# A transformer layer on eight cores: tiles turned by DMA instead of TensorE in the merged part, and another order at the start

**Trace summary.** The page is one execution under the profiler, slowest core; times in us unless marked ns, Lnnn a source line. Parts: engine busy times, 40 slices in busy tenths (PEclk is TensorE's granted clock), DMA queues, the critical chain, the costliest instruction groups (busy, mean ns, idle before and its releaser), DMA issues.

```text
span 1304.6 us, 24755 instructions; the slowest of 8 cores (1297.7 to 1304.6 us)
## 1 busy us (share of the span) xinstructions
PE 1168.6 (90%) x8327; PEld 636.2 (49%) x8327; DVE 663.6 (51%) x1085; ACT 612.0 (47%) x1261; POOL 484.1 (37%) x414
## 2 busy tenths in 40 slices
PE   1799898999799988866899998889999989999997
PEld 0344444455577776653345544444444434444443
DVE  4577564567588888864479996721111111111111
ACT  3366255664699988864456675721111111111111
POOL 0332234443588899973034452201111220000022
PEclk9899999999899999988999999989999999999999
DMA  8987334321200000049221406235752114443011
GB/s 171 192 151 123 45 80 84 66 59 49 34 2 3 2 3 2 3 60 236 60 61 38 97 1 98 38 60 98 126 99 49 65 49 81 78 70 63 17 49 64
DMA packets 54821, 88.98 MB, mean 68 GB/s; under 512 B 23688, under 2 KB 35220, under 8 KB 54700
## 3 DMA queue, kind: packets, MB, share of 16 engines
q0 software_dynamic: 22864, 45.13, 22.2%
q1 hardware_dynamic: 31836, 42.28, 12.0%
HBM read 112.91 MB, written 8.59 MB: 93 GB/s over the span
## 4 chain that ended last, share of the span: by engine, by line
PE 72%; DVE 6%; issue 6%; ACT 5%; POOL 5%; DMA 4%; SPq 1%; POOLq 0%; DVEq 0%; ACTq 0%
PE pb L716 20%; PE pb L728 12%; PE pb L892 7%; PE pb L753 4%; PE pb L775 4%; PE pb L798 3%; PE pb L841 3%; PE pb L1055 2%; PE pb L953 2%; DMA arena<-arena 2%; PE pb L454 2%; PE pb L968 2%; POOL arena L1658 2%; PE pb L1059 2%; PE pb L739 1%
## 5 line engine op out<-in xcount | busy, mean ns | idle before, releaser
L716 PE MATMUL pb<-arena 128*128 128x512 bf16 x1216 | 264.5, 381 | 5.2 <-DVE arena L631 3.5
L716 PEld LDWEIGHTS pb<-arena 128*128 128x128 bf16 x1216 | 119.3, 98 | 150.3 <-issue 8.4
L1396 DVE TENSOR_TENSOR arena<-pb,arena 128x512 bf16<-128x512 f32 x88 | 57.3, 686 | 244.4 <-ACT arena L1148 244.3
L1148 ACT ACTIVATE arena<-pb 128x512 bf16<-128x512 f32 x88 | 48.4, 594 | 230.0 <-PE pb L716 216.5
L728 PE MATMUL pb<-arena 128*128 128x512 bf16 x704 | 152.3, 379 | 0.0
L1264 ACT CAST arena<-pb 128x512 bf16<-128x512 f32 x224 | 124.2, 603 | 15.0 <-PE pb L1059 10.8
L1644 POOL DMA_DIRECT2D arena<-w_gu x40 | 21.5, 538 | 279.0 <-PE pb L716 207.8
L728 PEld LDWEIGHTS pb<-arena 128*128 128x128 bf16 x704 | 68.9, 98 | 83.1
L1055 PE MATMUL pb<-arena 128*128 128x128 bf16 x896 | 86.7, 219 | 23.3 <-DVE arena L1513 18.4
L671 POOL TENSOR_TENSOR arena<-arena 128x1024 f32<-128x1024 f32 x16 | 37.5, 2344 | 151.3 <-DVE arena L631 151.3
L1513 DVE TENSOR_TENSOR arena<-pb,arena 128x256 bf16<-128x256 f32 x192 | 78.5, 420 | 22.4 <-PE pb L1055 20.1
(11 more groups left out here) (214 smaller groups left out, 2300.3 us busy)
## 6 DMA issues: line engine op xcount, KB each, us to landing
arena<-w_gu POOLq DMA_DIRECT2D x44, 512.0 KB, 5.2
arena<-x SPq DMA_DIRECT2D x32, 512.0 KB, 6.8
out<-arena SPq DMA_DIRECT2D x16, 512.0 KB, 2.6
arena<-arena SPq DMA_DIRECT2D x24, 256.4 KB, 3.8
arena<-w_inr POOLq DMA_DIRECT2D x4, 1024.0 KB, 13.5
arena<-w_ckv POOLq DMA_DIRECT2D x4, 1024.0 KB, 12.6
arena<-w_dn POOLq DMA_DIRECT2D x7, 512.0 KB, 7.7
arena<-w_cqt POOLq DMA_DIRECT2D x1, 2048.0 KB, 33.0
```

The costliest lines, as they stand in the source:

```text
L716: ins = pe.matmul(out=bank(B + 2 * a_ + nn), lhsT=w_[:, c, a_, :], rhs=h3T[:, c, CS[tg * 2 + nn]], start=c == 0, stop=c == 7)
L1396: dve.tensor_tensor(out=aT[(h // 2) % NFF][:, CS[h % 2]], in0=src, in1=sg[h % 2], op=ALU.mult).then_inc(f_at, 1)
```

**Timings so far.**

| what | before |
|---|---|
| time, median of 3 runs | 1308.38 us |
| profiled execution, its own time | 1306.14 us |
| its span, slowest core | 1304.6 us |
| TensorE busy in the span | 1168.6 us (90%) |
| VectorE, ScalarE, GpSimd busy | 663.6, 612.0, 484.1 us |
| from 0 to 36 us: TensorE busy, DMA share, GB/s | 4.51 us, 0.87, 178 |
| from 36 to 60 us: the same | 18.99 us, 0.89, 185 |
| from 740 to 760 us (merged part): TensorE, VectorE, ScalarE busy | 20.00, 18.24, 12.76 us |
| DMA transpose of one 128x1024 tile in the front, issue to landing, least, median, most | 3.0, 3.6, 12.1 us |

**Reference program.**

```python
h = _rms_norm(x, g_mix_pre[l])
proj = h @ w_in[l]
aq, ak, av, dqkv, dgate, dalpha, dbeta = jnp.split(proj, IN_SPLITS, axis=-1)
aq = _rope(aq.reshape(b, s, ATTN_HEADS, ATTN_HEAD_DIM), positions)
...
mix = jnp.concatenate([attn_o, dn_o], axis=-1) @ w_out[l]
x = x + _rms_norm(mix, g_mix_post[l])
c = _memory_cross_attention(_rms_norm(x, g_cross_pre[l]), _rms_norm(mem, g_mem[l]),
                            w_cq[l], w_ckv[l], w_co[l])
x = x + _rms_norm(c, g_cross_post[l])
f = _swiglu(_rms_norm(x, g_ffn_pre[l]), w_gate_up[l], w_down[l])
x = x + _rms_norm(f, g_ffn_post[l])
```

**Modification.** In the merged part the 48 turns leave TensorE and VectorE and become DMA transposes that the SyncE queue issues, each kind with a semaphore for even and one for odd tiles. The cross product of a tile comes one beat later (25 beats in all), the output projections alternate between two PSUM pairs, and the fill products are placed anew. The weight loads for the network, four in beat 10 and three in beat 17, become single ones: four in beats 10 to 13, and five (two of the three cut in half) in beats 17, 19, 21, 23 and 24. In the front the first two tiles are turned by TensorE, they are normalised ahead of the rotary tables, the loads of x tiles 2 and 3 wait for the projection weights, small loads are moved, and the attention masks have a semaphore of their own.

```diff
+        NPT = 2
+        FRONT = [("ht", t, 0) for t in range(NPT)]
...
-                if kind == "a":
-                    pe.wait_ge(d_ht, 16 * (t + 1))
+                if kind == "ht":
+                    pe.wait_ge(n_h, t + 1)
+                    for c in range(8):
+                        ins = pe.transpose(out=f_bank(*x)[:, c, :], in_=hbn[t % 3][:, TS[c]], identity=identb)
+                    ins.then_inc(h_p, 1)
+                elif kind == "a":
+                    if t < NPT:
+                        pe.wait_ge(h_v, t + 1)
+                    else:
+                        pe.wait_ge(d_ht, 16 * (t + 1 - NPT))
...
-                        pe.wait_ge(d_gdn, 32)
+                        pe.wait_ge(d_cbd, 16)
...
         def act_front(act):
+            for t in range(2):
+                act_norm(act, t)
+            act.wait_ge(d_snk, 16)
+            act.activation(out=sink, in_=sink, func=AF.Exp).then_inc(at_k, 1)
             act.wait_ge(r_v, 8)
             act.activation(out=rtab[:, :, 1, 0:32], in_=rr, func=AF.Sin)
...
+            for t in range(NPT):
+                dve_norm(dve, t)
+                dve.wait_ge(h_p, t + 1)
+                dve.tensor_copy(out=hT_at(t), in_=f_bank("ht", t, 0)).then_inc(h_v, 1)
             dve.tensor_scalar(out=ang, in0=ang, scalar1=PI / 2, scalar2=None, op0=ALU.add).then_inc(r_v, 1)
             dve_angle(dve, 9, True)
             dve.memset(vtokA[:, :, :, 64:65], 1.0)
-            for t in range(2):
-                dve_norm(dve, t)
...
-            for t in range(2, 20):
-                if t >= 3:
-                    u = t - 3
-                    sp.wait_ge(n_h, u + 1)
-                    if u:
-                        sp.wait_ge(d_ht, 16 * u)
-                    sp.dma_start_transpose(out=hT_at(u), in_=hbn[u % 3]).then_inc(d_ht, 16)
-                if t >= 18:
-                    continue
+            def turn(u):
+                if u < NPT:
+                    return
+                sp.wait_ge(n_h, u + 1)
+                if u > NPT:
+                    sp.wait_ge(d_ht, 16 * (u - NPT))
+                sp.dma_start_transpose(out=hT_at(u), in_=hbn[u % 3]).then_inc(d_ht, 16)
+
+            for t in range(2, 18):
+                if t < 4:
+                    turn(t - 2)
+                    sp.wait_ge(d_wq[t - 2], 16)
+                else:
+                    sp.wait_ge(n_h, t - 3)
                 sp.dma_start(out=xbn[t % 4], in_=x_d[TS[t], :] if t < 16 else mem_d[TS[t - 16], :]).then_inc(d_x[t % 4], 16)
                 if t == 3:
-                    sp.dma_start(out=cbd, in_=cst_dn).then_inc(d_gdn, 16)
+                    sp.dma_start(out=cbd, in_=cst_dn).then_inc(d_cbd, 16)
+                if t >= 4:
+                    turn(t - 2)
+                if t == 6:
                     sp.dma_start(out=gdnb, in_=gdn_d.partition_broadcast(128)).then_inc(d_gdn, 16)
                     sp.dma_start(out=gmem, in_=gains["g_mem"].partition_broadcast(128)).then_inc(d_gm, 16)
-            sp.wait_ge(n_h, NT + 2)
-            sp.wait_ge(d_ht, 16 * (NT + 1))
-            sp.dma_start_transpose(out=hT_at(NT + 1), in_=hbn[(NT + 1) % 3]).then_inc(d_ht, 16)
+            turn(NT)
+            turn(NT + 1)
...
-        O_AT, T2_AT, S_AT, TP_AT, C_AT, T3_AT = 0, 2, 4, 5, 6, 8
+        assert max(POS[t] for t in range(8)) == 7
+
+        O_AT, T2_AT, S_AT, C_AT, T3_AT = 0, 2, 4, 7, 9
         MB = 16 + T3_AT
-        PO, PS, PC = 0, 1, 2
-
-
-        FILL = [(16, PO), (17, PO), (18, PO), (19, PO), (20, PS), (21, PO), (22, PS), (22, PO), (22, PS), (22, PO), (23, PS), (23, PO)]
+        PO, PS, PC, PX = 0, 1, 2, 3
+
+
+        FILL = [(16, PX), (17, PO), (18, PX), (19, PO), (20, PX), (20, PO), (21, PX), (21, PO), (22, PX), (22, PO), (23, PX), (24, PO)]
+        WG_AT, WD_AT = (10, 11, 12, 13), (17, 19, 21, 23, 24)
...
-            return {1: PS, 3: PC}.get(p, PO)
-
-        def tbank(kind, t):
-            return bankb(6 + TNO[(kind, t)] % 2)
+            return PS if p == 1 else PX if p % 2 else PO
...
+                        pe.wait_ge(m_t3[0], 16 * 8)
+                        pe.wait_ge(m_t3[1], 16 * 8)
...
         def pe_mid(pe):
-            def turn(kind, t, src, made, done):
-
-                n = TNO[(kind, t)]
-                pe.wait_ge(made, t + 1)
-                if n >= 2:
-                    pe.wait_ge(m_te, n - 1)
-                for c in range(8):
-                    ins = pe.transpose(out=tbank(kind, t)[:, c, :], in_=src(c), identity=identb)
-                ins.then_inc(done, 1)
-
             for g in range(MB):
                 if on(g, C_AT):
                     t = g - C_AT
-                    pe.wait_ge(m_te, TNO[("tp", t)] + 1)
+                    pe.wait_ge(m_tp[t % 2], 16 * (t // 2 + 1))
                     if t == 0:
                         pe.wait_ge(m_wa, 8)
                         pe.wait_ge(m_wd, 8)
@@ -752,19 +760,13 @@
                         for hf in range(2):
                             ins = pe.matmul(out=bank(2 * PC + hf), lhsT=mixT[:, c, XS[t]], rhs=vw[:, c, CS[hf]], start=c == 0, stop=c == 7)
                     ins.then_inc(m_c, 1)
-                if on(g, T3_AT):
-                    t = g - T3_AT
-                    turn("t3", t, lambda c: hb2[t % 2][:, TS[c]], m_h2, m_t3)
                 if on(g, O_AT) and g >= 2:
                     pe_out(pe, g)
                 if g == 5:
                     pe_vw(pe)
-                if on(g, TP_AT):
-                    t = g - TP_AT
-                    turn("tp", t, lambda c: Pb[t % 2][:, c % 4, TS[c // 4]], m_pn, m_tp)
                 if on(g, S_AT):
                     t = g - S_AT
-                    pe.wait_ge(m_te, TNO[("t2", t)] + 1)
+                    pe.wait_ge(m_t2[t % 2], 16 * (t // 2 + 1))
                     if t == 0:
                         pe.wait_ge(m_ka, 8)
                         pe.wait_ge(m_kd, 8)
@@ -776,9 +778,6 @@
                     ins.then_inc(m_s, 1)
                 if g == 3:
                     pe_wk(pe)
-                if on(g, T2_AT):
-                    t = g - T2_AT
-                    turn("t2", t, lambda c: hb1[t % 2][:, TS[c]], m_h1, m_t2)
                 for h in fills(g):
...
-            for p in range(4, NT):
+            for g in range(1, MB - 1):
+                p = g + 3
                 if p == 5:
                     for dst, k in ((gcpost, "g_cross_post"), (gfpre, "g_ffn_pre")):
                         sp.dma_start(out=dst, in_=gains[k].partition_broadcast(128)).then_inc(d_g4, 16)
-                sp.wait_ge(m_x1, p - 3)
-                if p == 8:
-                    sp.wait_ge(m_w, 16)
-                sp.dma_start(out=x1[p], in_=x_d[XS[p], :]).then_inc(d_r[p % 4], 16)
-            sp.wait_ge(m_tp, 16)
+                if p < NT:
+                    sp.wait_ge(m_x1, p - 3)
+                    if p == 8:
+                        sp.wait_ge(m_w, 16)
+                    sp.dma_start(out=x1[p], in_=x_d[XS[p], :]).then_inc(d_r[p % 4], 16)
+                if on(g, T2_AT):
+                    t = g - T2_AT
+                    sp.wait_ge(m_h1, t + 1)
+                    sp.dma_start_transpose(out=mixT[:, :, XS[t]], in_=hb1[t % 2]).then_inc(m_t2[t % 2], 16)
+                if on(g, T3_AT - 1):
+                    t = g - T3_AT + 1
+                    sp.wait_ge(m_h2, t + 1)
+                    sp.dma_start_transpose(out=mixT[:, :, XS[t]], in_=hb2[t % 2]).then_inc(m_t3[t % 2], 16)
+                if on(g, S_AT):
+                    t = g - S_AT
+                    sp.wait_ge(m_pn, t + 1)
+                    sp.dma_start_transpose(out=mixT[:, :, XS[t]], in_=Pb[t % 2].rearrange("p i k -> p (i k)")).then_inc(m_tp[t % 2], 16)
+            for i_ in range(2):
+                sp.wait_ge(m_tp[i_], 16 * 8)
...
-                mt, h, hf = n // 8, (n // 2) % 4, n % 2
+                mt, h, hf = (n // 2) % 2, n // 4, n % 2
...
-            def turned(kind, t, done):
-
-                dve.wait_ge(done, t + 1)
-                dve.tensor_copy(out=mixT[:, :, XS[t]], in_=tbank(kind, t)).then_inc(m_te, 1)
-
             for g in range(MB):
-                if on(g, T3_AT):
-                    turned("t3", g - T3_AT, m_t3)
...
+                if g in WG_AT:
+                    i = WG_AT.index(g)
+                    if i == 0:
+                        pool.wait_ge(m_k, 16)
+                    pool.dma_start(out=wg[i].rearrange("p c a n -> p (c a n)"), in_=w_gu[i]).then_inc(d_w[i], 16)
+                if g in WD_AT:
+                    if g == 17:
+                        pool.wait_ge(m_s1, 16)
+                    dst, c, n_ = wd0[WD_AT.index(g)]
+                    pool.dma_start(out=dst, in_=wdv[:, c:c + n_, :]).then_inc(d_wd, 16)
```

(87 more changed lines are left out.)

1 line of the change is left out of this document (removed).

**Predicted.** TensorE was taken to set the merged part's time, with beats of 11.70 us. From 1308.4 us, 29 us for the merged part and 8 us for the front were subtracted, giving 1271 us, between 1257 and 1287 us.

**After the run.** The kernel now needs 3.5% less time.

| | before | after |
|---|---|---|
| time, median | 1308.56 us (4 runs, 1307.58 to 1309.41) | 1263.79 us (4 runs, 1262.12 to 1266.42) |
| ratio of the times | | 0.9653, 95% interval 0.9626 to 0.968 |
| span, slowest core | 1304.6 us | 1262.2 us |

Faster by 44.8 us, or 3.5%. The predicted time was 1271 us.

What follows compares the result with a forecast made beforehand.

Steps and rivals of the forecast that it cites:

- Turns: 48 x 0.44 = 21 us, all on the path: Merged part: each turn of eight transposes holds TensorE 0.44 us; taking all 48 away saves 21 us.
- The waits ahead of the turns, 11.5 us, go too: Merged part: waits ahead of the turns, 8.8 + 2.7 = 11.5 us, vanish together with the turns.
- VectorE stays below the shorter beat: Merged part: VectorE loses 48 copies of 0.69 us, so it does not set the shortened beat.
- 3 us charged for the later cross product: Merged part: the cross product one beat later lengthens the last beats, where fill products stand; estimated cost 3 us.
- The merged part was put at 29 us: Merged part: about 29 us gained from turns and their waits, after the 3 us charge.
- The transposes hide, three to a beat: Merged part: DMA transposes, 3.6 us in the median, hide because products reading them come at least a beat later.
- the strongest way to a slower kernel: Merged part: in-order transposes beside weight loads take 12.1 us; 16 beats each lose 3 us net, about 1350 us; slower 0.05.
- The front: the first product at 36.1 us comes 11 us earlier, 8 us kept: Front: first product moves from 36.1 to near 25 us, hanging on the weights; 8 us of the 11 counted.
- The giving back: Front: transfers nearly saturated up to 60 us make a later tile waited for, returning part of the 11 us.

**Why the prediction was right in time and direction, and where its terms missed.**

The main cause of the 44.8 us is that 48 turns left TensorE, the engine that sets the beat of the merged part, while their replacement was kept from making it wait. The merged part fell from 287.8 to 247.9 us on the slowest core of each profile, and from 284.4 to 247.9 us in the mean of eight cores.

- *Turns: 48 x 0.44 = 21 us, all on the path.* Right. With dummy transposes put back on TensorE, which nothing waits for, the merged part grew by 20.1 us and the time from 1263.8 to 1286.0 us, and the beat was 11.70 us again against 10.36 us.
- *The waits ahead of the turns, 11.5 us, go too.* Right, but undersized. Over the whole merged part they were 13.5 us. Waits ahead of the output product fell from 6.7 to 4.4 us besides, and 192 fill products took 42.7 instead of 46.9 us, where TensorE before had run some of them at its lower clock after a wait. With only the turns moved they took 42.7 us too, so this came with the turns and not with the new places of the fills. 20.1 + 13.5 + 2.3 + 4.2 = 40.1 us, against 39.9 us measured; terms under 1 us are left out, so the closeness is in part luck. In the mean of eight cores it is 19.6 + 13.5 + 0.3 + 2.4 = 35.8 of 36.5 us. The clock was not in my sum at all.
- *VectorE stays below the shorter beat.* Right, with less room than its lost copies suggest: it was busy for up to 18.85 of 20 us after.
- *3 us charged for the later cross product.* Wrong, and by the traces of the other sign. With the turns moved, batched loads and the old beat TensorE waited 27.7 us for transposes; with batched loads and all else of the change 5.6 us, and the longest wait was shorter by about one beat. With single loads and the old beat it still waited 6.3 us, in the changed kernel not at all. The PSUM pairs and the places of the fills changed with the beat, so no run shows what the beat alone is worth. The merged part was put at 29 us and was 39.9 us; the cost charged here, the lower clock and the smaller waits are what was missing.
- *The transposes hide, three to a beat.* True of the whole change, false as a property of the transposes. With the turns alone moved the kernel took 1304.7 us, ratio 0.997: one transpose was 13.04 us in issue on the SyncE queue beside a batch of weight loads, where 1.22 us is usual, and the cross product waited up to 15.6 us. With single loads added the merged part fell from 281.2 to 261.4 us, with the rest of the new order to 247.9 us (means of eight cores 279.2, 258.0, 247.9 us). So the strongest way to a slower kernel that I named was real: it used up nearly the whole gain of the turns. Single loads and the later beat with its new order, which I read as detail, took it away.
- *The front: the first product at 36.1 us comes 11 us earlier, 8 us kept.* Wrong in its premise. The first product was not at 36.1 us:

```profile
25.98 0.59 PE L454 MATMUL pb<-arena 128*128 128x512 bf16 x1 [25.98 <-DMA arena<-arena]
...
36.20 0.58 PE L454 MATMUL pb<-arena 128*128 128x512 bf16 x1 [5.70 <-DMA arena<-arena]
```

  That is TensorE's timeline before: the chain that ended last passes through tile 1, at 36.20 us; tile 0 was projected from 25.98 us on. The 4.51 us of TensorE work before 36 us, in the table of before, said so. After, the first product starts at 23.34 us:

```profile
22.53 1.01 PE L455 MATMUL pb<-arena 128*128 128x128 bf16 x8 [3.21 <-DVE arena L446]
23.34 0.63 PE L466 MATMUL pb<-arena 128*128 128x512 bf16 x1
```

  2.6 us earlier, not 11 (in the mean of eight cores 25.8 to 21.5 us, 4.3 us). Nor did it hang on the weights: in TensorE's order the turn of tile 1 stands ahead of the first product, and its input came late because tile 1 of x landed only 15.78 us after its issue. At the end of the front 0.9 us was left on the slowest cores and 3.0 us in the mean. The giving back was foreseen and happened: tile 2, still turned by DMA, kept TensorE waiting 4.05 us. A later transpose took 14.87 us on the chain that ended last, but TensorE had other work and idled only 0.96 us for it.

```profile
3.40 15.78 DMA arena<-x
...
46.17 14.87 DMA arena<-arena
```
```profile
37.82 0.59 PE L466 MATMUL pb<-arena 128*128 128x512 bf16 x1 [4.05 <-DMA arena<-arena]
```

- *Not foreseen: the convolution, 3.9 us.* A copy of ScalarE was moved ahead of the norms of its step. Before, one product of the convolution waited 3.5 us for ScalarE; after, that wait is gone (views by line, before and after):

```profile
L953 PE MATMUL pb<-arena 128*128 128x512 bf16 x128 | 28.8, 379 | 3.5 <-ACT arena L1224 3.5
```
```profile
L948 PE MATMUL pb<-arena 128*128 128x512 bf16 x128 | 28.6, 379 | 0.0
```

  On some cores the products behind the wait were slower as well, 30.5 instead of 28.8 us for all 128. With front and copy alone the kernel took 1303.6 us, ratio 0.9962; with both taken out of the changed kernel it took 1273.9 us against 1263.8 us. The copy was not run by itself, so its share is read from the traces.

Sum: predicted 29 + 8 = 37 us; measured in the stages 39.9 + 0.9 + 3.9 - 0.7 - 1.6 = 42.4 us of span. The front was put 7 us too large and the merged part 11 us too small; in the mean of eight cores 5 us too large and 7.5 us too small, with 4.9 us of convolution not foreseen. That the misses went in opposite directions and the time came out within 8 us of the forecast is in part luck.

**What to carry to other kernels.**

Where one engine sets the beat, work taken from it counts in full (1.34 us a beat here, against 1.32 us counted), if what replaces it never makes it wait. The transfers on an in-order queue that replaced it needed two things here: no batch of large loads beside them, and a consumer late enough for the slowest of them, not the median. A chain of waits shows one path: before calling its entry "the first product", look at that engine's own timeline. And a stage compared between the slowest core of one profile and the slowest core of another carries the difference between the cores: take the mean of all cores before reading a few microseconds.

**What the runs showed of the hardware.**

- A DMA transpose of a 128x1024 tile landed 3.0 us after issue at the least (3.1 to 3.9 us in the median with the turns alone moved), and 21.4 us after it beside a batch of weight loads. The delay was also in the issue itself, 13.04 us against 1.22 us, so it passed to all transfers behind it in the SyncE queue. Single loads did not end this everywhere: in the changed kernel one transpose was 7.01 us in issue and the slowest took 17.1 us to land, and no product waited for them. The Trainium skill, "DMA: Bandwidth & Descriptors", Queues, rings and completion order, says that each transfer engine takes turns between the queues at packet granularity. The trace with the turns alone moved agrees as far as it goes: between 780 and 815 us the queue of the weight loads moved 3.15 MB and the hardware queue with the transposes 1.57 MB, and the transposes were late all the same.
- The transposes moved 12 MB more in all (hardware queue 42.28 MB before, 54.34 MB after), but their packets are small: 103,426 packets in all against 54,821.
- A wait of 4.84 us ahead of a turn was followed by products that took 16.45 instead of 13.8 us, in a stretch with a granted clock of 0.83; the wait cost about half its length again (2.65 us over 64 products).
